# First stage of a two-layer trunk: order of the norm's steps, passes of the gate columns, place of the fourth tile's transposes

### What does this kernel compute?

```python
def rmsnorm(x, g):
    y = x * lax.rsqrt(jnp.mean(x * x, axis=-1, keepdims=True) + EPS)
    return y * g

h = rmsnorm(x, norm_gains[0, 0])                       # (512, 1024)
hq, hf, hi, hg, gq, gk, gv, gr, ga = split_cols(h @ w_in, EVEN_SPLITS)   # ga: 16 columns
log_alpha = log_sigmoid(ga @ w_gate + b_gate) / 16.0   # w_gate: 16 x 256
...
m = concatenate([o_a, o_b]) @ w_out                    # two gated recurrences
x = x + rmsnorm(m, norm_gains[0, 1])
x = x + rmsnorm(square(relu(rmsnorm(x, norm_gains[0, 2]) @ w1)) @ w2, norm_gains[0, 3])
# layer 1: latent attention and a second MLP in the same frame
```

### Which lines change?

The gain row is loaded ahead of the first token tile, and its two halves are announced one by one, so that VectorE waits for one half at a time. ScalarE forms two means, splits two tiles and two weight units, and only then forms the other two means. The high and low parts of the gate columns lie side by side as 32 columns; one pass multiplies both by `h_hi`, a second one the high part by `h_lo`. The result has 32 rows (high-part and low-part products), and `w_gate` is loaded twice, one copy below the other, so that the next product adds them. The fourth token tile is turned in the middle of the `k` columns' first half instead of after it.

```diff
@@ -321,7 +321,7 @@
         gbc = sb("gbc", [P, D])
         vec = sb("vec", [P, V_ROWS])
         lbt = sb("lbt", [P, 6, HEADS])
-        w_gate = sb("w_gate", [GATE_RANK, HEADS * GLA_DK])
+        w_gate = sb("w_gate", [2 * GATE_RANK, HEADS * GLA_DK])
         ropec = sb("ropec", [P, 2])
         sq = sb("sq", [P, 2, T])
         tmp = sb("tmp", [P, 2, T])
@@ -352,7 +352,7 @@
             state = sb("state", [P, NT - 1, P], F32, s2)
             t_f = sb("t_f", [P, T], F32, s2)
             t_g = sb("t_g", [P, T], F32, s2)
-            ga_t = sb("ga_t", [GATE_RANK, T], F32, s2)
+            ga_t = sb("ga_t", [2 * GATE_RANK, T], F32, s2)
         with ExitStack() as s3:
             sb("under_s3", [P, KD, 2, T], F32, s3)
             v_tok = sb("v_tok", [P, NT, D], F32, s3)
@@ -572,8 +572,15 @@
             c = n // len(gains)
             return [(slice(a * c, (a + 1) * c), g) for a, g in enumerate(gains)]
 
+        def gate_weights(u):
+            return w_slot(u)[0][:, 0:2 * KD * GATE_RANK].rearrange("p (k c) -> p k c", k=KD)
+
         def pieces(u):
             hi, lo = w_slot(u)
+            if u == unit_no[("ga", 0)]:
+                both = gate_weights(u)
+                src = stage[:, buffer_of[u], 0:KD * GATE_RANK].rearrange("p (k c) -> p k c", k=KD)
+                return [(src, both[:, :, 0:GATE_RANK], both[:, :, GATE_RANK:2 * GATE_RANK], None)]
             if buffer_of[u] == SPARE:
                 hi, lo = [v.rearrange("p (k c) -> p k c", k=2) for v in (hi, lo)]
                 gains = units[u][1]
@@ -731,8 +738,8 @@
             def load_x(t):
                 sp.dma_start(x_tok[:, t, :], x[0, tokens(t), :]).then_inc(x_in[t], 16)
 
+            sp.dma_start(grow, norm_gains[0, 0:1, :]).then_inc(grow_in, 16)
             load_x(0)
-            sp.dma_start(grow, norm_gains[0, 0:1, :]).then_inc(grow_in, 16)
             load_x(1)
             load(0)
             load(1)
@@ -740,7 +747,8 @@
             load_x(3)
             for r, src in small:
                 sp.dma_start(vrows[r:r + src.shape[0], :], src).then_inc(vec_in, 16)
-            sp.dma_start(w_gate[:, :], gla_w_gate[0]).then_inc(vec_in, 16)
+            for r in (0, GATE_RANK):
+                sp.dma_start(w_gate[r:r + GATE_RANK, :], gla_w_gate[0]).then_inc(vec_in, 16)
             sp.dma_start(ropec[:, :], rope_const).then_inc(vec_in, 16)
             for u in range(2, unit_no[("w1", 0, 0, 0)]):
                 load(u)
@@ -861,23 +869,27 @@
                 nc.scalar.activation(rinv[:, slot, :], rinv[:, slot, :], ACT.Exp, scale=-0.5).then_inc(ready, 1)
 
             def first_norm():
-                for t in range(NT + 1):
-                    if t < NT:
-                        c = slice(t, t + 1)
-                        act.wait_ge(x_in[t], 16)
-                        if t >= 1:
-                            act.wait_ge(first_squared, t)
-                        nc.scalar.activation(junk, x_tok[:, t, :], ACT.Square,
-                                             accum_out=x_sum[:, c]).then_inc(first_squared, 1)
-                        act.wait_ge(first_squared, t + 1)
-                        ch.link(nc.scalar.activation(r_out[:, c], x_sum[:, c], ACT.Ln, bias=eps[:, 0:1], scale=1.0 / D))
-                        nc.scalar.activation(r_out[:, c], r_out[:, c], ACT.Exp, scale=-0.5).then_inc(first_r, 1)
+                def mean(t):
+                    c = slice(t, t + 1)
+                    act.wait_ge(x_in[t], 16)
                     if t >= 1:
-                        if t == 2:
-                            split_high(act, 0)
-                        token_high(START, t - 1)
-                        if t == 2:
-                            split_high(act, 1)
+                        act.wait_ge(first_squared, t)
+                    nc.scalar.activation(junk, x_tok[:, t, :], ACT.Square,
+                                         accum_out=x_sum[:, c]).then_inc(first_squared, 1)
+                    act.wait_ge(first_squared, t + 1)
+                    ch.link(nc.scalar.activation(r_out[:, c], x_sum[:, c], ACT.Ln, bias=eps[:, 0:1], scale=1.0 / D))
+                    nc.scalar.activation(r_out[:, c], r_out[:, c], ACT.Exp, scale=-0.5).then_inc(first_r, 1)
+
+                mean(0)
+                mean(1)
+                token_high(START, 0)
+                split_high(act, 0)
+                token_high(START, 1)
+                split_high(act, 1)
+                mean(2)
+                mean(3)
+                token_high(START, 2)
+                token_high(START, 3)
                 split_high(act, 2)
                 split_high(act, 3)
 
@@ -926,7 +938,7 @@
 
             n = tile_no[("ga", 0)]
             wait_tile(act, n)
-            nc.scalar.copy(ga_t[:, :], bank[n % 2][0:GATE_RANK, :]).then_inc(ga_ready, 1)
+            nc.scalar.copy(ga_t[:, :], bank[n % 2][0:2 * GATE_RANK, :]).then_inc(ga_ready, 1)
             pump(unit_no[("ga", 0)])
 
             def decay(p, lv):
@@ -1326,12 +1338,13 @@
                 dve.wait_ge(x_in[t], 16)
                 dve.wait_ge(first_r, t + 1)
                 for h, g_bank in ((0, po), (1, misc)):
+                    if t == 0:
+                        dve.wait_ge(gain_ready, h + 1)
                     nc.vector.scalar_tensor_tensor(out=xr[:, 2 * t + h, :], in0=x_tok[:, t, h * T:(h + 1) * T],
                                                    scalar=r_out[:, t:t + 1], in1=g_bank[:, :], op0=ALU.mult,
                                                    op1=ALU.mult).then_inc(x_new[START], 1)
 
             def first_norm():
-                dve.wait_ge(gain_ready, 1)
                 scale_x(0)
                 scale_x(1)
                 token_low(START, 0)
@@ -1872,21 +1885,33 @@
                     ins = mm3(bank[n % 2][:, :], wh[:, k, c], wl[:, k, c], src_hi[:, k, :], src_lo[:, k, :], k == 0, k == kt - 1)
                 ins.then_inc(tile_done, 1)
 
-            def first_pair(u, n, cols):
+            def gate_rank(u, dst, c):
+                both = gate_weights(u)
+                for k in range(KD):
+                    nc.tensor.matmul(dst[0:2 * GATE_RANK, c], both[:, k, :], h_hi[:, k, c], start=k == 0, stop=False)
+                    ins = nc.tensor.matmul(dst[0:GATE_RANK, c], both[:, k, 0:GATE_RANK], h_lo[:, k, c], start=False,
+                                           stop=k == KD - 1)
+                return ins
+
+            def first_pair(u, n):
 
                 for half in range(2):
                     c = slice(half * 2 * P, (half + 1) * 2 * P)
                     if half == 1:
-                        turn_tokens(START, 3)
-                        pe.wait_ge(vec_in, 16 * 9)
+                        pe.wait_ge(vec_in, 16 * 10)
                         nc.tensor.transpose(po[:, 0:V_ROWS], vrows[:, :], ident[0:V_ROWS, 0:V_ROWS]).then_inc(vec_done, 1)
                     pe.wait_ge(x_split[START], 4 * half + 4)
                     for d in range(2):
                         pe.wait_ge(lo_ready, u + d + 1)
-                        wh, wl = slot(u + d, cols[d])
-                        for k in range(KD):
-                            ins = mm3(bank[(n + d) % 2][0:cols[d], c], wh[:, k, :], wl[:, k, :], h_hi[:, k, c], h_lo[:, k, c],
-                                      k == 0, k == KD - 1)
+                        if d == 0:
+                            ins = gate_rank(u, bank[n % 2], c)
+                        else:
+                            wh, wl = slot(u + d, P)
+                            for k in range(KD):
+                                if half == 0 and k == KD // 2:
+                                    turn_tokens(START, 3)
+                                ins = mm3(bank[(n + d) % 2][:, c], wh[:, k, :], wl[:, k, :], h_hi[:, k, c],
+                                          h_lo[:, k, c], k == 0, k == KD - 1)
                         if half == 1:
                             ins.then_inc(tile_done, 1)
                         elif d == 0:
@@ -1904,11 +1929,11 @@
             pe.wait_ge(consts_ready, 3)
             pe.wait_ge(grow_in, 16)
             for h, g_bank in ((0, po), (1, misc)):
-                ins = nc.tensor.matmul(g_bank[:, :], ones[0:1, :], grow[:, h * T:(h + 1) * T], start=True, stop=True)
-            ins.then_inc(gain_ready, 1)
+                nc.tensor.matmul(g_bank[:, :], ones[0:1, :], grow[:, h * T:(h + 1) * T], start=True,
+                                 stop=True).then_inc(gain_ready, 1)
             turn_tokens(START, 0)
             turn_tokens(START, 1)
-            first_pair(unit_no[("ga", 0)], tile_no[("ga", 0)], (GATE_RANK, P))
+            first_pair(unit_no[("ga", 0)], tile_no[("ga", 0)])
 
             def out_head(name, j, t, idx, order):
```

### Where does the old version spend its time?

The page is one execution under the profiler, slowest core; times in us unless marked ns, Lnnn a source line. Parts: engine busy times, 40 slices in busy tenths (PEclk is TensorE's granted clock), DMA queues, the critical chain, the costliest instruction groups (busy, mean ns, idle before and its releaser), DMA issues.

```text
span 1198.1 us, 16327 instructions
## 1 busy us (share of the span) xinstructions
PE 1166.8 (97%) x5851; PEld 963.2 (80%) x5851; DVE 808.8 (68%) x1232; ACT 624.6 (52%) x1161; POOL 120.2 (10%) x129
## 2 busy tenths in 40 slices
PE   6999999999999999999999999999999999999997
PEld 5777788887888888888888877777978888888886
DVE  4466867885666687678477367864577687668474
ACT  5553655554656355545445766554555544545431
POOL 2222311310021112120000000100000000000000
PEclk9999999999999999999999999999999999999999
DMA  4331122124413332332232232202423232231221
GB/s 129 105 87 54 54 59 66 53 89 141 164 58 104 123 105 88 105 123 71 71 106 85 66 91 60 73 34 88 158 81 105 96 123 87 88 122 53 88 88 70
DMA packets 87490, 108.18 MB, mean 90 GB/s; under 512 B 9186, under 2 KB 48195, under 8 KB 87428
## 3 DMA queue, kind: packets, MB, share of 16 engines
q1 hardware_dynamic: 85684, 101.85, 27.1%
q0 software_dynamic: 1744, 5.51, 1.4%
HBM read 104.20 MB, written 2.10 MB: 89 GB/s over the span
## 4 chain that ended last, share of the span: by engine, by line
PE 83%; DVE 8%; ACT 6%; issue 2%; DMA 1%; POOL 0%; DVEq 0%; SPq 0%; ACTq 0%
PE bank L1856 22%; PE bank L1858 22%; PE bank L1857 22%; PE pp L1857 2%; PE pp L1858 2%; PE pp L1856 2%; PE po L2336 2%; PE pp L1998 1%; PE pp L1901 1%; DVE w_lo L610 1%; ACT w_hi L601 1%; PE pp L2317 1%; ACT w_hi L599 1%; PE po L2009 0%; PE misc L1858 0%
## 5 line engine op out<-in xcount | busy, mean ns | idle before, releaser
L1856 PE MATMUL bank<-h_lo,w_hi 128*128 128x512 f32 (+4 forms) x764 | 292.9, 383 | 8.6 <-DVE h_lo L1321 4.1
L1858 PE MATMUL bank<-h_hi,w_hi 128*128 128x512 f32 (+4 forms) x764 | 289.9, 379 | 0.0
L1857 PE MATMUL bank<-h_hi,w_lo 128*128 128x512 f32 (+4 forms) x764 | 289.7, 379 | 0.0
L1856 PEld LDWEIGHTS bank<-h_lo,w_hi 128*128 128x128 f32 (+1 forms) x764 | 142.5, 187 | 39.1 <-issue 5.1
L1858 PEld LDWEIGHTS bank<-h_hi,w_hi 128*128 128x128 f32 (+1 forms) x764 | 142.5, 186 | 27.2
L1857 PEld LDWEIGHTS bank<-h_hi,w_lo 128*128 128x128 f32 (+1 forms) x764 | 142.6, 187 | 25.7
L1856 PE MATMUL bank<-wx,a_hl 128*128 128x512 f32 x320 | 125.4, 392 | 0.1
L599 ACT CAST wx<-raw 128x1024 fp32r<-128x1024 f32 x72 | 74.6, 1049 | 96.1 <-DVE raw L1551 64.9
L1858 PE MATMUL bank<-wx,a_hl 128*128 128x512 f32 x320 | 124.6, 389 | 0.0
L1857 PE MATMUL bank<-wx,a_hl 128*128 128x512 f32 x320 | 124.5, 389 | 0.0
L1562 DVE TENSOR_TENSOR y<-y,bank 128x512 f32<-128x512 f32 x80 | 54.7, 684 | 87.4 <-PE bank L1858 87.3
(11 more groups left out here) (364 smaller groups left out, 2166.8 us busy)
## 6 DMA issues: line engine op xcount, KB each, us to landing
stage<-in_mlp_w SPq DMA_DIRECT2D x66, 512.0 KB, 3.7
raw<-in_mlp_w SPq DMA_DIRECT2D x50, 512.0 KB, 3.5
stage<-in_ev_w_in SPq DMA_DIRECT2D x28, 512.0 KB, 3.8
spare<-in_mlp_w SPq DMA_DIRECT2D x12, 512.0 KB, 4.6
stage<-in_ev_w_out SPq DMA_DIRECT2D x8, 512.0 KB, 3.5
stage<-in_od_w_out SPq DMA_DIRECT2D x8, 512.0 KB, 3.5
stage<-in_od_w_in SPq DMA_DIRECT2D x10, 256.0 KB, 2.9
x_tok<-in_x SPq DMA_DIRECT2D x4, 512.0 KB, 5.4
```

What stands on the lines that cost most here:

```text
L1856: nc.tensor.matmul(dst, wh, xl_, start=first, stop=False)
L1857: nc.tensor.matmul(dst, wl, xh, start=False, stop=False)
L1858: return nc.tensor.matmul(dst, wh, xh, start=False, stop=last)
```

### What were the times without the change?

| what | value |
|---|---|
| median of 3 runs | 1200.69 us (1199.39 to 1202.21) |
| the profiled execution's own time | 1199.81 us |
| span in the profile | 1198.1 us |
| TensorE busy | 97% of the span |
| VectorE / ScalarE / GpSimd busy | 68% / 52% / 10% |
| chain that ended last | TensorE 83%, VectorE 8%, ScalarE 6%, issue 2%, DMA 1% |

### What was expected?

The prediction took the stage as bound by a hand-over between engines, then TensorE working almost without pause; -2.4 - 1.7 - 0.9 - 1.5 + 1.2 = about -5.3 us gave 1195.4 us, range 1193.2 to 1198.6.

### Did it help?

Faster: a run takes 0.55% less time than it did.

After the change the kernel takes 1194.07 us (median of 6 runs, 1192.57 to 1196.74) against 1200.79 us before (6 runs, 1198.43 to 1202.21): ratio 0.9945, 95% interval 0.9931 to 0.9958. The medians differ by 6.7 us. So the profile shows less than half of what the medians show, and both have to be explained.

What follows compares the result with a forecast made beforehand.

Steps and rivals of the forecast that it cites:

- four savings: Stage before the first product with `w_gate`: 2.4 us earlier split, 1.7 and 0.9 us fewer passes, 1.5 us wait hidden.
- An earlier row by halves, and no third square in front of the second tile's split: Start of the stage: scaling starts near 6.5 us, second tile's split ends near 12.7 instead of 15.1, -2.4 us.
- 16 passes for 24: Gate columns: -1.7 us at 0.21 us a pass in the first half, -0.9 at 0.12 in the second.
- The fourth tile turned inside: Inside the second tile's half: hides the fourth tile's split, saving the 1.49 us wait and up to half a microsecond more.
- Costs of 1.2 us: Third tile's transposes: moved square costs 0 to 0.5 us; earlier passes may run longer at 0.21 us, up to 1 us.
- Weights stay ahead: After the stage: weights are split some microseconds ahead, so TensorE was expected to carry the gain to the end.
- the first cost: At the third tile's transposes: moving ScalarE's square of that tile back costs 0 to 0.5 us.
- The fear that weights would come late: Later tiles, strongest other side: freed time returns as waits for weights, kernel within 0.2%, at 1200.0 us; same 0.14.

### Why was the prediction right?

The main cause is that the stage in front of the first product with `w_gate` became 6.45 us shorter in the profiled execution (that product starts at 31.76 instead of 38.21 us) and TensorE, which limits the kernel from there on, does the rest of its work that much earlier. In a second profiled execution of the changed kernel the product started 7.17 us earlier, and the span was 7.5 us shorter (1190.6 against 1198.1). The measured time fell from 1200.79 to 1194.07 us. The prediction added up four savings to 6.5 us and took off 1.2 us for costs.

- *An earlier row by halves, and no third square in front of the second tile's split: 2.4 us.* Measured: the gate columns start 2.32 us earlier. With ScalarE's old order put back alone they start 1.08 us later (1197.70 us against 1202.06 before the change on that chip), with the row's old place and single release put back alone 1.33 us later (1196.82 us). Each holds about half, and they add up. Inside this term the prediction was off, and that its total fits is partly luck: it let the row land 0.4 us sooner and the scaling start near 6.5 us. The row's first product started 1.91 us sooner, but the first tile, now loaded behind the row, was squared 0.79 us later, so that the scaling waited for the first mean until 6.95 us. The release by halves gained nothing: the second broadcast ended at 6.15 us, before that mean was ready at 6.85.
- *16 passes for 24: 1.7 us in the first half, 0.9 in the second.* In the profile 1.68 and 0.88. But this term depends on the pace at which TensorE happens to run these passes, 0.21 us each (slow) or 0.12 (fast). With three passes put back the stage grew by 1.75 us (start of the gate columns to the product with `w_gate`) where the first half ran mostly 0.21 us a pass, and by 0.90 us where it ran at 0.12 throughout: then the first half's saving turns into a wait for the third tile's scaling (0.64 us). With the three passes the kernel took 1195.43 us against 1194.24 beside it, with overlapping intervals, and in another run 1195.04 us, whose ratio to the kernel before (0.9947) is close to that of the whole change (0.9945). The 1.7 us is thus a saving of some executions, and the times do not show it.
- *The fourth tile turned inside: the 1.49 us wait and a little more.* In the profile 1.57; with the transposes put back behind the half, the wait of 1.49 us returned and the product with `w_gate` came 1.40 us later (1197.11 us).
- *Costs of 1.2 us: the moved square at the third tile's transposes, and a longer stretch at the slow pace.* In the first profile neither came: the transposes followed the last pass without a wait, and the pace rose while the third tile was turned, as before, so the earlier start brought no more passes at the slow pace. This is the term that was mis-sized: without it the sum is 6.5 us, and 6.7 was measured. Where passes ran at the fast pace the first cost appeared, as 0.64 us.
- *Weights stay ahead, TensorE carries the gain to the end.* It did to within 0.03 us up to 131 us, and in the second profile of the same kernel to near 200 us (7.11 us ahead) and to the end. The fear that weights would come late did not show. What did show in the first profile was another wait, not foreseen: 1.9 us at a product of the recurrence, with a granted clock of 0.50 behind it, together 3.97 us. It is most of why that profile shows 3.1 us of gain and the medians 6.7.

The sizes of that loss were seen apart: with the wait but without the fall of the clock 1.74 us went, with both 2.78 to 3.97. The wait was there in the first profile of the change and in the four of kernels with a part put back, and absent before and in two later profiles, of the whole change and of the kernel with three passes. The same two kernels thus ran with it and without it, so it is no fixed price of the change. The four with a part put back ran on one chip and the two later ones on another, so whether the chip or the single execution decides is not shown.

Three things stay open. The kernel before was profiled once, at the slow pace and without the wait; whether it has the fast pace or the wait in other runs (1198.13 to 1202.78 over 23) was not traced. The sizes of the parts come from one execution of each kernel, and the gate columns of one and the same kernel (three passes) started at 12.39 and at 13.05 us. The times confirm the whole, but hardly its parts: with one part put back the ratios to before are 0.9947 to 0.9972, against 0.9945 for the whole change, and all intervals but that of ScalarE's old order (0.9959 to 0.9985) overlap the whole change's (0.9931 to 0.9958).

### What carries over to other kernels?

At the start of a kernel, look at which of a short chain's releases comes last for each engine, and put only that in front; here a row loaded first and a square moved back by two steps gave 2.3 us, and transposes moved into a running product 1.4. Count what is pushed back: the row in front cost the first tile 0.79 us. Price passes at the pace of the stretch they run in, and look whether the next step is ready when they end: eight fewer passes in the first half were worth 1.7 us at one pace and almost nothing at the other. When one profile and the medians disagree, follow the shift between the two traces from group to group; a constant shift that breaks at one wait names the place, and a second profile tells whether the wait belongs to the change.

### What did the runs show of the hardware?

**VectorE and GpSimd.** The wait of 1.9 us goes back to a step 11 us ahead of it. VectorE in the first profile of the change (start us, us, engine, line, operation), around the step that makes the decayed keys, and GpSimd beside it:

```profile
...
120.14 0.43 DVE L1389 TENSOR_TENSOR xl<-y,dec 128x256 f32<-128x256 f32 x1
...
120.47 1.34 DVE L1391 TENSOR_TENSOR xl<-y,dec 128x256 f32<-128x256 f32 x1
...
122.07 1.26 DVE L1391 TENSOR_TENSOR xl<-y,dec 128x256 f32<-128x256 f32 x1
...
```

```profile
...
120.31 1.21 POOL L801 TENSOR_TENSOR dec<-b_sb 128x512 f32<-128x512 f32 x1 [17.97 <-DVE xl L1391]
...
121.89 1.16 POOL L801 TENSOR_TENSOR dec<-b_sb 128x512 f32<-128x512 f32 x1 [0.36 <-DVE xl L1391]
...
```

The same step in its second profile, VectorE and then GpSimd:

```profile
...
119.48 0.44 DVE L1389 TENSOR_TENSOR xl<-y,dec 128x256 f32<-128x256 f32 x1
...
120.47 0.44 DVE L1391 TENSOR_TENSOR xl<-y,dec 128x256 f32<-128x256 f32 x1
...
```

```profile
...
119.68 5.18 POOL L801 TENSOR_TENSOR dec<-b_sb 128x512 f32<-128x512 f32 x3 [18.02 <-DVE xl L1391]
...
```

In the first, two of VectorE's products took 1.34 and 1.26 us and GpSimd's subtractions 1.21 and 1.16; in the second VectorE's took 0.44 each and GpSimd's three took 5.18 together, 1.73 each. One of the two is served and the other held up. (GpSimd's spans are rough.) At the next step of this kind the second profile has the first outcome as well: two of VectorE's products took 1.27 and 1.26 us there, GpSimd's subtractions 1.16 and 1.15. GpSimd begins 0.17 and 0.20 us behind the same product of VectorE, so the two executions arrive there alike and part there. VectorE ends the step at 123.33 and 120.91 us, which is 1.70 us later in the first beyond the 0.72 us between their first products with `w_gate`; everything that VectorE does up to TensorE's wait stays late by that. The Trainium skill, "SBUF — State Buffer", section "Who interferes with whom", says that a VectorE operation with both inputs in SBUF and a GpSimd operation that reads SBUF exclude each other, and that "Issue order, not op shape, decides who blocks." The traces agree with exclusion (0.44 against 1.34 us for the same operation); that the order of issue decided here was not tried.

**TensorE's pace.** Passes of 256 columns stood 0.21 us apart in the first half, wholly or for the most part, in six of the eight profiles and 0.12 apart in two; in the same kernel the change from one to the other came once before 12.85 us and once after 16.25, and before the change after 20.25. The slow pace is 1.8 times the fast one (0.213 and 0.117 us a pass). Twelve equal products of the recurrence differ alike, 1.55 and 0.88 us, between the first profile, where the granted clock of 137 to 140 us reads 0.54, and the second, where it reads 1.00:

```profile
...
137.63 1.55 PE L2067 MATMUL misc<-vbuf,ke_t 128*64 128x128 f32 x12
...
```

```profile
...
133.85 0.88 PE L2067 MATMUL misc<-vbuf,ke_t 128*64 128x128 f32 x12
...
```

So I take the slow pace for the lower of the two levels, 1.2 GHz; this is an inference, for the granted clock of that stretch reads 1.00 in the profile of the change (the stretch and its us, busy us and instructions of PE, PEld, DVE, ACT and POOL, then granted clock, DMA share, GB/s):

```profile
...
12.80:16.20 3.40, 3.37 (x16) 2.51 (x17) 2.63 (x3) 3.27 (x9) 0.00 (x0) 1.00 0.70 188
...
```

So at the start of this kernel the pace of equal passes had to be read from their starts; that column did not show it. Nor does the DMA traffic tell the two paces apart: its share is 0.70 in this stretch and 0.70 under the fast passes of the kernel with three passes (12.4 to 15.1 us). The Trainium skill, "TensorE: Matmul & The Clock Gate", section "What's actually happening", calls the number of passes at the slow level "run-variable"; these traces agree, with 0 and 16 such passes in the gate columns' first half in two executions of one kernel. What sets the moment was not tried.
